# Eight of seventeen normalised tiles transposed by DMA instead of TensorE in the first stage of a decoder layer

### Which function is being tuned?

```python
h = rms_norm(x, norm_pre)                       # (rows, 1024)
proj = h @ w_in
u, v, g_sg, x_lru, g_lru = jnp.split(proj, ...)
z = rms_norm(v per head group, sg_norm)
s = chunk_spatial_mix(z, sg_w, sg_b)            # needs z of all rows of a chunk of 128
y_sg = u * s * silu(g_sg)
...                                             # conv, gated recurrence over x_lru -> y_lru
merged = sig_a(h) * (y_sg @ Wa) + sig_b(h) * (y_lru @ Wb)
x += rms_norm(merged @ w_out, norm_post)
x += sigmoid(x @ w_ple_gate + b) * (p @ w_ple)
```

### What does the change do?

Tiles 0 to 8 are handled as before. For tiles 9 to 16 the TensorE transposes and the copies from PSUM to hT fall away. SyncE issues a transposing DMA from xn straight into hT instead, as soon as VectorE has written xn; these issues stand behind the loads of x on SyncE's queue. TensorE waits for the DMA's landing before it reads such a tile, and VectorE waits for it before it writes the same xn buffer again, three tiles later.

```diff
+TD = 9
...
     for j in range(NSTEP):
-        if j < NT:
+        if j < TD:
             take(("T", j), [6 + j % 2])
...
         def wait_hT(te, t):
 
+            if t >= TD:
+                te.wait_ge(d_hT[t % 3], 16 * ((t - TD) // 3 + 1))
+                return
             te.wait_ge(dve_hT if t % 2 else act_hT, t // 2 + 1)
...
             for j in range(2, NSTEP):
-                if j < NT:
+                if j < TD:
                     transposes(j)
...
-                if j < NT and j % 2 == 0:
+                if j < TD and j % 2 == 0:
                     copy_hT(j)
...
-                if t >= 3:
+                if t >= TD + 3:
+                    ve.wait_ge(d_hT[t % 3], 16 * ((t - 3 - TD) // 3 + 1))
+                elif t >= 3:
                     ve.wait_ge(pe_T, t - 2)
...
-                if j < NT and j % 2:
+                if j < TD and j % 2:
                     copy_hT(j)
...
+            for t in range(TD, NT):
+                sp.wait_ge(dve_xn, t + 1)
+                sp.dma_start(out=hT[:, :, t * 128:t * 128 + rows(t)], in_=xn(t)[0:rows(t), :], transpose=True).then_inc(d_hT[t % 3], 16)
             sp.wait_ge(dve_nv, 2 * NT)
```

More of the change, by code:

```diff
@@ L181, in build_nc @@
         d_o = sem("d_o")
+        d_hT = [sem(f"d_hT{i}") for i in range(3)]
         d_wab = sem("d_wab")
```

### What does the profiler show before the change?

How to read it: one execution, slowest core, us unless ns; L and a number is a source line. 1 busy time by engine, 2 the same in 40 slices (tenths; PEclk the granted TensorE clock), 3 DMA queues, 4 the chain that set the end, 5 groups by cost and what they waited for, 6 DMA issues and landing times.

```text
span 726.9 us, 10276 instructions; the slowest of 8 cores (722.0 to 726.9 us)
## 1 busy us (share of the span) xinstructions
PE 707.0 (97%) x3833; PEld 337.3 (46%) x3897; DVE 437.8 (60%) x584; ACT 357.5 (49%) x540; POOL 99.9 (14%) x165
## 2 busy tenths in 40 slices
PE   6889999999999999999999999999999999999997
PEld 2445444444444444444444444444444444444444
DVE  4689564688797968779883412412313255666657
ACT  4677545969687786968764022021021123433343
POOL 2479330010101001010111000100100000000000
PEclk9699999999999999999999999999999999999999
DMA  8964053321303031230336511321131575455633
GB/s 178 257 195 76 14 81 52 57 37 23 59 1 58 1 59 20 40 59 0 60 47 144 87 30 30 47 42 29 30 59 30 131 153 151 146 156 170 172 111 123
DMA packets 38359, 58.38 MB, mean 80 GB/s; under 512 B 20068, under 2 KB 20516, under 8 KB 37928
## 3 DMA queue, kind: packets, MB, share of 16 engines
q0 software_dynamic: 12240, 25.20, 22.3%
q1 hardware_dynamic: 25920, 32.46, 14.9%
q10 hardware_dynamic: 152, 0.06, 0.1%
HBM read 68.88 MB, written 9.72 MB: 108 GB/s over the span
## 4 chain that ended last, share of the span: by engine, by line
PE 92%; DVE 2%; DMA 2%; ACT 1%; issue 1%; POOL 1%; DVEq 0%; POOLq 0%; ACTq 0%; SPq 0%
PE psA L435 60%; PE psA L593 8%; PE psA L615 8%; PE psA L422 6%; PE psA L443 2%; DMA ylru<-xin 2%; PE psA L466 2%; PE psA L632 2%; DVE zy L909 1%; PE psA L410 1%; PE psA L456 1%; PE psA L452 1%; PE psA L613 1%; POOL smalls L1158 1%; DVE ylru L881 1%
## 5 line engine op out<-in xcount | busy, mean ns | idle before, releaser
L435 PE MATMUL psA<-hT,ring 128*128 128x512 bf16 x1499 | 336.0, 379 | 3.2 <-DVE zy L909 0.8
L435 PEld LDWEIGHTS psA<-hT,ring 128*128 128x128 bf16 x1536 | 148.3, 98 | 175.7 <-issue 1.6
L1154 POOL DMA_DIRECT2D ring<-wst x80 | 43.4, 551 | 402.0 <-PE psA L476 220.4
L1045 DVE SCALAR_TENSOR_TENSOR S<-S,psA 128x1024 f32<-128x1024 f32 x16 | 19.5, 1220 | 110.3 <-PE psA L435 110.3
L967 DVE SCALAR_TENSOR_TENSOR mg<-mg,pv 128x1024 f32<-128x1024 f32 x48 | 61.6, 1284 | 26.0 <-ACT mg L703 25.1
L788 ACT ACTIVATE S<-psA,hb 128x1024 f32<-128x1024 f32 x16 | 17.8, 1115 | 117.6 <-PE psA L435 116.9
L1158 POOL TENSOR_TENSOR smalls<-smalls,nhalf 128x2 f32<-128x2 f32 (+2 forms) x68 | 50.9, 752 | 175.4 <-DVE smalls L1089 132.1
L422 PE MATMUL psA<-ring,hT 128*128 128x512 bf16 (+1 forms) x272 | 65.4, 395 | 3.6 <-ACT hT L666 3.6
L615 PE MATMUL psA<-hT,zy 128*128 128x512 bf16 (+2 forms) x280 | 64.3, 373 | 0.4 <-issue 0.2
L593 PE MATMUL psA<-ring,mg 128*128 128x512 bf16 (+1 forms) x272 | 61.3, 379 | 0.1
L435 PE MATMUL psA<-ylru,ring 128*128 128x512 bf16 x248 | 56.1, 379 | 0.4
(11 more groups left out here) (135 smaller groups left out, 811.1 us busy)
## 6 DMA issues: line engine op xcount, KB each, us to landing
ring<-wst POOLq DMA_DIRECT2D x80, 256.0 KB, 6.1
hT<-xin SPq DMA_DIRECT2D x16, 512.0 KB, 4.4
yout<-ylru SPq DMA_DIRECT2D x16, 512.0 KB, 2.9
ylru<-xin SPq DMA_DIRECT2D x10, 512.0 KB, 9.3
mg<-xin SPq DMA_DIRECT2D x6, 512.0 KB, 9.8
hT<-wpg POOLq DMA_DIRECT2D x2, 1024.0 KB, 18.6
S<-pin POOLq DMA_DIRECT2D x1, 1056.0 KB, 11.8
wab<-wabx POOLq DMA_DIRECT2D x1, 512.0 KB, 5.9
```

The source lines that it names most:

```text
L435: m = mm(psA[:, BANKS[key][h], :], lhsT=ring[:, i % NRING, k, :], rhs=src[:, k, c0:c0 + 512], start=(k == 0), stop=(k == KC - 1))
L1045: stt(out=ta(v), in0=ta(v), scalar=1.0, in1=pair(("bA", v)), op0=ALU.add, op1=ALU.mult)._wait_ge(pe_bA, v + 1).then_inc(dve_t1, 1)
L1154: ge.dma_start(out=ring[:, i % NRING].rearrange("p k n -> p (k n)"), in_=wst[i]).then_inc(d_o if i >= O0 else d_r[i % NRING], 16)
```

### How long did it take before?

| what | before |
|---|---|
| time, median of 3 runs (lowest to highest) | 726.99 us (726.06 to 727.18) |
| profiled execution: time, span of the slowest core | 728.29 us, 726.9 us |
| TensorE busy (PE) | 707.0 us, 97% of the span |
| VectorE, ScalarE, GpSimd busy | 437.8, 357.5, 99.9 us |
| chain that ended last | PE 92%, DVE 2%, DMA 2%, ACT 1% |
| of it the transposes (L410) | 1% |
| granted clock of TensorE, mean of each core | 0.99 to 1.00 |

### Faster or slower?

The kernel needs nearly the same time, 0.44% more.

The changed kernel takes 730.57 us (median of four runs, 729.35 to 731.78) against 726.84 us for the kernel before in the same comparison: a ratio of 1.0044, 95% interval 1.0029 to 1.0060. It became slower, by 3.7 us. The profiled execution took 730.57 us; its slowest core, core 4, spans 729.2 us. Core 4 of the kernel before spans 724.5 us, so this core lost 4.7 us, and it is the one to compare.

A forecast was written before the change was run, and what follows sets the result against it. TensorE was taken as the bound where the change acts: 0.44 us out of eight steps, 3.5 us in all, slightly less for the 64-row last tile, minus 0.2 to 0.8 us for landings, gave 723.8 us, range 722.6 to 727.0.

The forecast's parts named there:

- TensorE bounds the stage: From 50 to 70 us TensorE is busy without a gap at full clock; VectorE has about 10% idle, ScalarE about 20%.
- each block of transposes taken out gives 0.44 us: In the steps of v, 0.44 of 3.90 us is transposes; eight steps lose it, 3.5 us in all.
- VectorE and ScalarE can follow the shorter step: Copies to hT go, 0.7 to 1.0 us every second step on VectorE and ScalarE, letting both keep pace.
- the shift reaches the end: After this stage the kernel is a chain that is 92% TensorE, so the gain was expected to reach the end.
- the landing time: Transposing DMAs into hT were expected to land 2.7 to 3.5 us after issue, as in the last stage.
- just fits: Tile 10's hT lands by about 53.8 us at worst, and its reader on TensorE begins near 53.7.
- may cost a little once: Tile 9's transpose queues behind the load of x tile 16; 0.2 to 0.8 us came off for landing risks.
- The strongest way to the other side: Transposes landing in 7 us stall TensorE about 1 us in eight steps, about 732 us; slower by over 0.2%: 0.11.

The follow-up runs named there:

- run 184: Not a label: 184 counts matmuls. That run: the changed kernel from tile 11 on, gate weights and refills moved behind the last transpose; 725.75 us, ratio 0.9964.

### Why was the prediction wrong?

The prediction was that the change saves 3.5 us less a little, 723.8 us, with 722.6 to 727.0 us as the range. The kernel took 730.57 us, 3.7 us more than before.

The main cause: the first tile handed to DMA, tile 9, is ready at about 43 us, while the last loads of x still fill the DMA engines. Its transpose needed 9.3 us to land on the slowest core. TensorE stood still for 4.5 us there, and the matmuls after it began at the 1.2 GHz level, 1.3 us more; with two shorter waits of 1.4 and 0.4 us for later tiles this exceeds the 3.6 us gained. Runs showed it from three sides. With tile 9 alone transposed by DMA the kernel took 732.39 us, more than with all eight. With three loads of x taken away, tile 9's transpose landed in 3.8 to 6.0 us over the cores, in place of 6.9 to 9.6. And with the later weight loads moved out of the way, the kernel took 730.45 us with tiles 9 to 16 by DMA but 725.75 us with tiles 11 to 16: those two early tiles cost 4.7 us.

Point by point:

- That TensorE bounds the stage and that each block of transposes taken out gives 0.44 us was right. With six tiles by DMA and no large load beside them, TensorE's time from the first matmul of v in step 8 to the last fell from 50.3 to 47.6 us on every core, 0.44 us for each tile.
- That VectorE and ScalarE can follow the shorter step was right: in that run 184 matmuls of v ran without a gap.
- That the shift reaches the end was right for the loss: on core 4 v ended 4.7 us later, and so did the kernel. Of the gain only a part arrived. In the kernel with six tiles by DMA, 2.7 us were won in the stage, and the rest became 0.7 to 1.2 us longer in the profiled execution, most of it a wait of 0.5 to 0.9 us for one of the last stage's transposing DMAs that the kernel before does not have. The mean span of its cores fell by 2.0 us and its time by a ratio of 0.9964, which is 2.6 us with an interval of 1.5 to 3.7.
- The step that failed is the landing time. The prediction took 2.7 to 3.5 us from the kernel's last stage, added the issue, and found that hT "just fits"; tile 9, behind the load of x tile 16, "may cost a little once". It took 0.2 to 0.8 us off the gain for this. In the first stage the landing was 3.1 to 9.3 us on core 4, and this term came to 8.2 us there: 6.9 of TensorE held up and 1.3 of low clock. Landings near 2.7 to 3.5 us came back when nothing large was in the DMA engines: with the weights moved behind the last transpose, they were 2.6 to 3.9 us for tiles 11 to 16.
- The prediction checked this fit for tile 10, by rows that begin at 46 and 50 us. Its sum slips a little: 49.36 us, when tile 10's xn is written, 1.2 for the issue and 3.5 for the slowest landing make 54.1 us, not 53.8, so even by its own rows the worst case came 0.4 us after the reader at 53.7. That is not what stalled the kernel. Tile 9 is ready some 4 us earlier, and the kernel before already showed what it would meet. On its core 4, from 40 to 50 us (same columns as the other fences by stretch, the last two DMA share and GB/s):

```profile
40.00:50.00 10.00, 9.59 (x63) 5.14 (x64) 7.72 (x21) 7.16 (x26) 7.53 (x9) 1.00 0.69 238
```

- The strongest way to the other side was named with the right mechanism, transposes landing in 7 us beside the loads, but spread over eight steps as 1 us each. It was one long wait and at most two short ones, and it got too small a chance. The fall of the clock after the wait was not in the sum at all.
- A second cause lay in wait: 512 KB of gate weights and the ring refills in steps 10 to 14. It costs the changed kernel little (1.0044 with them in place, 1.0031 with them moved, and the intervals overlap), but it decided the kernels without the first wait: starting at tile 11 without moving them gave 733.85 us, because tile 12's transpose took 10.3 us beside those weights. That two such places exist was seen only when the first was removed.

Left open: why the wait differs so much from core to core (2.2 to 4.8 us for tile 9 in the profiled execution of the changed kernel), why the clock fell behind some waits and not behind others of the same length, why a DMA of the last stage comes late when only tiles 11 to 16 are moved, and whether a transpose is slowed by the bytes ahead of it or by taking turns with them packet by packet.

### What carries over to other kernels?

A DMA's landing time belongs to the stretch in which it was read: before moving work from a saturated engine to DMA, read the DMA share of the very stretch where the new transfer is issued, and what is issued in the 10 us around it. Here a transpose that lands in 3 us on idle DMA engines took up to 10 us beside 0.5 to 1.25 MB of loads, and moving loads that nobody needs yet, and starting two tiles later, turned a loss of 3.7 us into a gain of about 2.6 us (1.5 to 3.7). And a late tile costs more than its wait when TensorE's clock falls in it, as it did on six of the eight cores here.

### What did the runs show of the hardware?

- A transposing DMA of one tile, 128 rows of 1024 bf16 values, lands in 3.0 to 3.9 us with no large load beside it (2.6 to 2.7 for the last tile of 64 rows). Beside 512 KB of weights from another queue it took 6.0 to 10.6 us over the cores. Issued from ScalarE's queue instead of SyncE's beside the loads of x, it took 9.4 us (6.3 to 9.5 over the cores).
- It is made of many small packets: five full tiles and the half one gave 5824 packets, all under 512 B. The Trainium skill, "DMA: Bandwidth & Descriptors", Queues, rings and completion order, says that an engine takes turns between queues packet by packet; that would make a queue of small packets slow beside a queue of large ones. The 9.4 us on ScalarE's queue fit this, and so do its 159 packets beside 169 of the loads, with a fourteenth of their bytes, from 46 to 48 us on core 4. But no run here shows the turns themselves.
- After a wait of 4.5 us TensorE came back at 0.51 of its clock, the 1.2 GHz level, and the next 48 matmuls took 1.3 us longer than at the full clock. With tile 9 alone by DMA sixteen matmuls behind a wait of 2.9 us took 4.94 instead of 3.62 us (1.3 us). But in the first of these executions 48 matmuls behind a wait of 3.6 us ran at the full clock on core 6 (10.52 us), so a wait of this length does not always bring the clock down.
